# Low parts of weights subtracted on GpSimd in pieces of about 256 columns

**Trace summary.** How to read it: one execution, slowest core, us unless ns; L and a number is a source line. 1 busy time by engine, 2 the same in 40 slices (tenths; PEclk the granted TensorE clock), 3 DMA queues, 4 the chain that set the end, 5 groups by cost and what they waited for, 6 DMA issues and landing times.

```text
span 1340.2 us, 22174 instructions
## 1 busy us (share of the span) xinstructions
PE 1294.9 (97%) x8228; PEld 1221.5 (91%) x8228; DVE 871.3 (65%) x1959; ACT 565.2 (42%) x1332; POOL 477.1 (36%) x461
## 2 busy tenths in 40 slices
PE   8999999999999999998999999998999999999997
PEld 7999998999899999997888999998999989998886
DVE  5685868586677848669555323654778677776455
ACT  3444646364744535356101012533565545656200
POOL 3323221233224142246533324563333234334531
PEclk9999999999999999998999999999999999999999
DMA  6001010101010111214233311122111112115242
GB/s 227 33 28 36 17 49 32 49 33 48 33 40 25 37 45 52 63 29 137 68 126 126 111 32 61 66 83 75 36 48 45 48 44 64 41 46 194 69 161 79
DMA packets 46922, 88.25 MB, mean 66 GB/s; under 512 B 4048, under 2 KB 29648, under 8 KB 46688
## 3 DMA queue, kind: packets, MB, share of 16 engines
q1 hardware_dynamic: 44368, 78.45, 17.8%
q10 hardware_dynamic: 2448, 8.39, 1.6%
HBM read 66.84 MB, written 19.98 MB: 65 GB/s over the span
## 4 chain that ended last, share of the span: by engine, by line
PE 82%; DVE 9%; ACT 5%; issue 2%; POOL 1%; DMA 1%; DVEq 0%; SPq 0%; ACTq 0%; POOLq 0%
PE bank L2023 41%; PE bank L2174 13%; PE bank L2091 11%; PE bank L2146 8%; PE bank L2113 6%; DVE ring L1808 2%; DVE pb L1790 1%; PE bank L2062 1%; PE bank L2131 1%; ACT rtmp L1390 1%; DVE big L1607 1%; PE bank L2196 1%; DVE big L1847 1%; DVE tb L1737 1%; ACT vtok L1426 1%
## 5 line engine op out<-in xcount | busy, mean ns | idle before, releaser
L2023 PE MATMUL bank<-big,wsp 128*128 128x344 f32 (+2 forms) x3024 | 550.4, 327 | 8.4 <-DVE big L1607 4.5
L2023 PEld LDWEIGHTS bank<-big,wsp 128*128 128x128 f32 x3024 | 481.1, 189 | 15.0 <-POOL wsp L1067 4.2
L1066 POOL TENSOR_SCALAR wsp<-wraw 128x1024 fp32r<-128x1024 f32 (+4 forms) x92 | 84.3, 917 | 529.7 <-PE bank L2023 414.9
L1808 DVE TENSOR_TENSOR ring<-bank,ring 128x512 fp32r<-128x512 f32 (+3 forms) x280 | 154.9, 569 | 71.6 <-ACT ring L1477 44.8
L2174 PE MATMUL bank<-big,wsp 128*128 128x512 f32 x800 | 191.5, 397 | 1.5 <-DVE big L1847 1.2
L2174 PEld LDWEIGHTS bank<-big,wsp 128*128 128x128 f32 x800 | 149.3, 188 | 36.4 <-DVE big L1847 1.7
L1067 POOL TENSOR_TENSOR wsp<-wraw,wsp 128x1024 fp32r<-128x1024 f32 (+4 forms) x92 | 179.3, 1949 | 7.7
L2023 PE MATMUL bank<-h1t,wsp 128*128 128x344 f32 (+2 forms) x1080 | 173.9, 322 | 1.4 <-DVE lraw L1655 1.4
L2023 PEld LDWEIGHTS bank<-h1t,wsp 128*128 128x128 f32 x1080 | 170.2, 188 | 3.6 <-DVE lraw L1655 1.7
L1477 ACT ACTIVATE ring<-bank 128x512 fp32r<-128x512 f32 (+1 forms) x200 | 106.0, 555 | 112.8 <-PE bank L2113 80.4
L2146 PE MATMUL bank<-ring,vtok 128*128 128x256 f32 (+1 forms) x1040 | 143.3, 279 | 2.0 <-DVE ring L1808 1.0
(11 more groups left out here) (138 smaller groups left out, 1497.6 us busy)
## 6 DMA issues: line engine op xcount, KB each, us to landing
wraw<-in_w SPq DMA_DIRECT2D x47, 512.0 KB, 3.4
wraw<-y_scratch SPq DMA_DIRECT2D x17, 448.0 KB, 3.8
woraw<-in_wo SPq DMA_DIRECT2D x12, 512.0 KB, 5.3
y_scratch<-ot SPq DMA_DIRECT2D x37, 128.0 KB, 1.7
xres<-in_x SPq DMA_DIRECT2D x8, 512.0 KB, 4.7
h_scratch<-res ACTq DMA_DIRECT2D x8, 512.0 KB, 2.6
gate_scratch<-gtmp SPq DMA_DIRECT2D x8, 512.0 KB, 2.9
gate<-gate_scratch SPq DMA_DIRECT2D x8, 512.0 KB, 3.7
```

The costliest lines, as they stand in the source:

```text
L1066: pool.wait_ge(S["pool_step"], tick(nc.gpsimd.tensor_scalar(hi, raw, 1.0, 1.0, ALU.mult, ALU.mult)))
L1808: V.tensor_tensor(to, bank[T_BANK[t]][from_, 0:w], lo_hi(R[from_, r % NRING, 0, 0:w]), ALU.subtract)\
L2023: ins = mm(dst, wsp[:, SLOT[kind, u], a, k, :], rhs[:, b, k0 + k, c0:c0 + w], start=(k == 0 and a == 0 and b == 0), stop=last)
```

**Starting point.**

- time, median of 3 runs: 1339.77 us (1339.58 to 1344.28)
- profiled execution: 1342.14 us, its span 1340.2 us
- busy: PE, weight loads: 1294.9 us (97%), 1221.5 us (91%)
- busy: VectorE, ScalarE, GpSimd: 871.3 us (65%), 565.2 us (42%), 477.1 us (36%)
- chain that ended last: PE 82%, DVE 9%, ACT 5%, issue 2%, POOL 1%, DMA 1%
- L1067, low parts of weight tiles: 92 instructions, 179.3 us busy
- L1116, low parts of output weights on GpSimd: 11 instructions

**Reference program.**

```
h = concat(meta, x)
y = even_layer(h)      # x @ w_in -> differential attention (A) and stick-breaking attention (B),
                       # each gated by SiLU, concatenated, @ w_out
h = layer_norm(alpha * h + y)
y = odd_layer(h)       # x @ w_in -> low-rank q and kv latents, rotary key, attention (C),
                       # gated by SiLU, @ w_out
h = layer_norm(alpha * h + y)
return h[meta tokens dropped]
```

**Patch.** The low part is written by several `tensor_tensor` instructions over column ranges, where one wrote it before. A weight tile of 8 blocks is cut into four pieces of 256 columns, one of 4 blocks into two, one of 2 blocks stays whole; a tile of 7 blocks (the gated attention output, `y`) is cut into 384, 384 and 128 columns. A row block of the output weights is cut into four pieces of 256. Only the last piece signals. High parts, VectorE's share of the output weights and the order on every engine stay.

```diff
-            def split(hi, lo, raw):
+            def split(hi, lo, raw, parts=1):
 
                 pool.wait_ge(S["pool_step"], tick(nc.gpsimd.tensor_scalar(hi, raw, 1.0, 1.0, ALU.mult, ALU.mult)))
-                return nc.gpsimd.tensor_tensor(lo, raw, lo_hi(hi), ALU.subtract)
+                size = -(-raw.shape[1] // parts)
+                for a in range(0, raw.shape[1], size):
+                    b = min(a + size, raw.shape[1])
+                    ins = nc.gpsimd.tensor_tensor(lo[:, a:b], raw[:, a:b], lo_hi(hi[:, a:b]), ALU.subtract)
+                return ins
...
-                        ins = split(wsp[:, i % 2, 0, 0:kt, :], wsp[:, i % 2, 1, 0:kt, :], from_)
+                        ins = split(wsp[:, i % 2, 0, 0:kt, :], wsp[:, i % 2, 1, 0:kt, :], from_, max(kt // 2, 1))
...
             def out_weight(layer, k):
 
                 pool.wait_ge(S["wo_hi"], KD * layer + WO_ORDER[layer].index(k) + 1)
-                nc.gpsimd.tensor_tensor(wok[:, 1, k, :], raw_out(layer, k), lo_hi(wok[:, 0, k, :]), ALU.subtract)\
-                    .then_inc(S["wo_split_pool"], 1)
+                for a in range(0, D, D // 4):
+                    part = slice(a, a + D // 4)
+                    ins = nc.gpsimd.tensor_tensor(wok[:, 1, k, part], raw_out(layer, k)[:, part], lo_hi(wok[:, 0, k, part]),
+                                                  ALU.subtract)
+                ins.then_inc(S["wo_split_pool"], 1)
```

**Outcome.** The edit hardly moved the run time (+0.49%).

The changed kernel took 1347.48 us (median of 5 runs, 1345.78 to 1349.1) where the kernel before took 1340.27 us in the same session: a ratio of 1.0049, 95% interval 1.003 to 1.0068, about 6.6 us more (the medians lie 7.2 us apart). The profiled execution took 1346.28 us with a span of 1344.3 us, 4.1 us over the span before; it was the second fastest of the five.

The account below looks back on a forecast made before the run. TensorE was taken to bound the kernel. A gain of 4 to 7 us, less 2 to 4 at layer 0's output weights and 1 to 2 at splits elsewhere, summed to about 1.5 us saved: 1338 us, range 1331 to 1345.

Parts of the forecast that it names:

- What bounds the kernel: Whole kernel: TensorE, matmuls busy 97% of the span; GpSimd counts only where TensorE waits for it or for VectorE.
- The exclusion of GpSimd and VectorE: Subtractions on both engines with all operands in SBUF appear to exclude each other, a whole instruction at a time.
- The direct price: GpSimd's subtractions: 0.17 us per instruction, some 0.5 us more a tile, about 30 us in all, nearly all in idle time.
- The gain: VectorE gets its turn sooner at the start, differential weights, scans and its output weights: together 4 to 7 us saved.
- The 1.4 us at the start: Where TensorE waited 1.47 us for VectorE beside a GpSimd subtraction: TensorE gains about 1.4 us.
- the forecast 1 us: VectorE's output weights (L1847): about 1 us gained, as at a few differential weights and the scans.
- The output weights: Layer 0's output weights, GpSimd without a pause: six blocks at 0.5 us put 2 to 4 us on the path.
- the splits that TensorE waits for elsewhere cost 1 to 2 us: Splits outside layer 0's output weights that TensorE waits for: GpSimd's later finish costs 1 to 2 us.
- two buffers let a split run a tile ahead: GpSimd's weight splits: running a tile ahead puts nearly all of the about 30 us added into idle time.
- The way named as the strongest for a slower kernel: Most stick-breaking units: delayed splits and query copies behind them stall TensorE, 1348 us; slower by over 0.5% had chance 0.14.
- the 0.5% that had most of the chance: Whole kernel: a time within 0.5% of the kernel before, given chance 0.64.

**Why the prediction was wrong.**

**The main cause.** Cutting GpSimd's subtraction opens gaps in which VectorE's waiting instruction goes first; where the subtraction stands ahead of something that TensorE needs at once, TensorE pays for it. One tile shows it: with nothing cut but the gate weights of the first stick-breaking unit, the kernel took 1345.92 us against 1341.32 (ratio 1.004, 1.0026 to 1.0053). Two scans slip in between its four pieces, the tile takes 4.74 us where it took 2.39, the copy of queries behind it in GpSimd's order ends late, TensorE stands for 2.91 us (before, 0.93 us for VectorE), and its clock then falls to the lower level for about 3.4 us. With that tile, two like it, one y tile and one output weight block whole again and the other 81 left in pieces, the kernel took 1341.49 us, a ratio of 1.0004 (0.9995 to 1.0013).

**What bounds the kernel: right.** TensorE does (its matmuls are busy 96% of the span after the change), and GpSimd's time counts only where TensorE waits for it or for VectorE beside it.

**The exclusion of GpSimd and VectorE: right.** A scan of 0.98 us took 2.33 behind a whole subtraction and 0.98 between pieces. The Trainium skill's page "SBUF — State Buffer" (section "Who interferes with whom") says that a VectorE instruction with two inputs in SBUF contends with a GpSimd instruction that reads SBUF, and that the second to issue is blocked until the first ends; the trace agrees, with that 2.33 us.

**The direct price: right in kind, somewhat large.** About 0.5 us a tile was forecast; a tile that nothing interrupts took 2.82 us in four pieces and 2.39 in one, 0.43 us. By the prediction's own 0.17 us an instruction the 218 more come to 37 us, not the 30 it wrote. Most of it is hidden, as forecast, but not all: with the same number of pieces, all but the last of a tile only 16 columns wide, 2.1 us went in layer 1.

**The gain: named rightly, too large.** 4 to 7 us were forecast from the start, the differential weights, the scans and VectorE's output weights. With the first 20 tiles alone in pieces the kernel took 1338.06 us against 1340.86 (0.9971 to 0.9988 as a ratio), 2.8 us, from two places at the differential weights, where TensorE had waited 1.17 and 1.30 us for VectorE. The 1.4 us at the start did not come: cutting the very first tile let VectorE in there too, the tile took 4.73 us and not 2.35, and TensorE began its first product 1.6 us later. Nor is that wait of TensorE's always there to be won: of four traces with the first tiles whole, two have it (1.47 and 1.48 us) and two do not. At the scans a gain, 0.93 us of wait shortened to 0.17, was taken back at once by the late query copy; another, about 0.8 us at 550 us, stayed. At VectorE's output weights the forecast 1 us came: TensorE's waits of 0.52 and 0.68 us for them are gone.

**The output weights: right size, wrong block.** 2 to 4 us were forecast, from six blocks in a row and the last of them late. With the y tiles and output weights alone in pieces the kernel took 1343.51 us against 1340.86 (1.0015 to 1.0035). But TensorE waited 4.25 us for the first block, ahead of which two scans had run, and 0.63 for the last.

**The step that failed: "the splits that TensorE waits for elsewhere cost 1 to 2 us".** It named the delay by VectorE's instructions let in, but worked the 1 to 2 us out from no row, and looked for TensorE's waits at the splits alone. Cutting the 12 tiles of the stick-breaking stage alone took the kernel to 1347.73 us against 1340.86 (1.0027 to 1.0053), some 5 us. That two buffers let a split run a tile ahead is no cover there: at the first unit, where 5.0 us went, TensorE was not waiting for the split, but for the query copy that stands behind it on GpSimd (at two later units it did wait for the split, 1.2 and 1.3 us). Cut into as many pieces but with no room for a scan, the same tile took 2.82 us and TensorE lost 0.4 us around it. The way named as the strongest for a slower kernel, query copies behind late splits and 1348 us, is the mechanism that showed. That its time came so near is in part chance: it had most units of the stage stall, where one did most of it, and in the changed kernel's trace the stage lost 4.6 us (349 to 526 us). That the ratio, 1.0049, still lies within the 0.5% that had most of the chance is luck as well.

**Left open.** The profiled execution of the changed kernel is one of its faster ones, and that of the kernel before one of its slower ones (1342.14 us against a median of 1340.27), so the traces show 4.1 us of the 7.2 between the medians. Over the changed kernel's five runs the granted clock averaged 0.991, against 0.9945 in 23 later runs of the kernel before; where the other four lost time was not seen. One candidate is at about 220 us, where three other kernels with the first 20 tiles cut lost 1.5 us at the lower clock in their traces and the changed kernel in its trace lost none. Nor do the gaps explain everything: with as many pieces, all but the last of a tile 16 columns wide, the kernel still took 1345.94 us against 1340.86 (1.0025 to 1.0049), though it lost little at the two places where the scans cost most. How much of the changed kernel's loss is the pieces' overhead was not measured apart.

**What to carry to other kernels.**

Where GpSimd and VectorE exclude each other by whole instructions, cutting one engine's instruction hands the turn to the other: what the waiting engine wins, the cut engine loses, plus a fixed cost per piece (0.14 us here, 0.43 us for three more). So cut only where the critical path waits for the engine let in, and leave whole what stands ahead of something that it needs from the engine that is cut, be it a later instruction in the same queue. Price a cut by what can run in its gaps (1.9 us in 4.74 here), not by its own overhead alone.

**What had not been expected of the hardware.**

A wait of 2.9 us on TensorE was followed by about 3.4 us at half clock (0.83 granted over 10 us, six matmuls 2.00 to 2.22 us in place of 1.29), in the changed kernel and with the single tile cut; with the wait absent, before and with the uneven pieces, the same stretch was granted 1.00. In the trace of the single tile that added 1.6 us to a wait that had put TensorE 2.3 us back.

Shorter waits were followed by it in some traces and not in others. At about 220 us TensorE waits 1.45 and 0.53 us in the changed kernel, and the clock stays at 1.00; in three other kernels with the first 20 tiles cut (in one of them unevenly) it waits as long at the same place, the clock fell to the lower level (0.78 to 0.88 granted from 222 to 228 us), and 1.5 us went. At 517 us a wait of 1.59 us left the clock at 1.00 before, and one of 1.71 us with the uneven pieces was followed by the lower level. What decides between them is not shown here.

The Trainium skill's page "TensorE: Matmul & The Clock Gate" (section "What's actually happening") says that the clock goes by how busy TensorE has been of late and has two states, 2.4 and 1.2 GHz; the trace agrees in the two levels, with the 0.83 and the matmul times here.
